# Moving the VectorE slabs of w_ada to other places in the weight stream of a gated trunk layer

**Trace summary.** How to read it: one execution, slowest core, us unless ns; L and a number is a source line. 1 busy time by engine, 2 the same in 40 slices (tenths; PEclk the granted TensorE clock), 3 DMA queues, 4 the chain that set the end, 5 groups by cost and what they waited for, 6 DMA issues and landing times. The chain is left out here.

```text
span 2571.9 us, 39829 instructions
## 1 busy us (share of the span) xinstructions
PE 2420.3 (94%) x16288; PEld 2204.3 (86%) x16288; DVE 1750.2 (68%) x2128; ACT 1034.1 (40%) x1109; POOL 181.0 (7%) x155
## 2 busy tenths in 40 slices
PE   5699999999998999889899979989999999999998
PEld 3478799887898898889799979989788899888998
DVE  2647777778777787898677767657867555444544
ACT  3233343333443454444344433433534444444443
POOL 1000413133133000000000000000000000000000
PEclk9899999999999999999999989999999999999999
DMA  9878777878877775545366648657778656555552
GB/s 323 306 251 302 250 274 260 297 260 291 284 270 242 272 253 169 171 160 187 128 213 212 214 149 289 200 196 262 248 259 285 206 181 198 195 184 179 190 178 104
DMA packets 296989, 584.56 MB, mean 227 GB/s; under 512 B 10324, under 2 KB 35412, under 8 KB 295316
## 3 DMA queue, kind: packets, MB, share of 16 engines
q1 hardware_dynamic: 291408, 559.98, 63.9%
q0 software_dynamic: 4144, 22.28, 2.4%
q10 hardware_dynamic: 1300, 0.35, 0.1%
HBM read 569.98 MB, written 12.58 MB: 227 GB/s over the span
## 5 line engine op out<-in xcount | busy, mean ns | idle before, releaser
L862 DVE TENSOR_TENSOR wlo<-raw,whi 128x1024 fp32r<-128x1024 f32 x800 | 983.4, 1271 | 597.2 <-ACT whi L487 594.5
L487 ACT ACTIVATE whi<-raw 128x1024 fp32r<-128x1024 f32 x800 | 803.4, 1052 | 1209.6 <-PE gps L294 1172.4
L294 PE MATMUL gps<-whi,hs 128*128 128x512 f32 (+1 forms) x2816 | 874.6, 389 | 35.2 <-DVE wlo L862 28.1
L294 PE MATMUL gps<-hs,whi 128*128 128x256 f32 x3584 | 665.8, 288 | 46.1 <-DVE wlo L862 19.8
L294 PEld LDWEIGHTS gps<-whi,hs 128*128 128x128 f32 x2816 | 531.8, 189 | 144.2 <-DVE wlo L862 31.1
L294 PEld LDWEIGHTS gps<-hs,whi 128*128 128x128 f32 x3584 | 566.9, 195 | 58.8 <-issue 32.0
L294 PE MATMUL gps<-wlo,hs 128*128 128x512 f32 (+1 forms) x1408 | 544.8, 387 | 0.0
L294 PE MATMUL gps<-ffs,whi 128*128 128x256 f32 x2752 | 501.9, 285 | 10.8 <-DVE wlo L862 10.8
L294 PE MATMUL gps<-hs,wlo 128*128 128x256 f32 x1792 | 511.2, 285 | 0.0
L294 PEld LDWEIGHTS gps<-ffs,whi 128*128 128x128 f32 x2752 | 431.6, 193 | 12.8 <-DVE wlo L862 12.4
L294 PE MATMUL gps<-ffs,wlo 128*128 128x256 f32 x1376 | 390.5, 284 | 0.0
(11 more groups left out here) (246 smaller groups left out, 1204.2 us busy)
## 6 DMA issues: line engine op xcount, KB each, us to landing
raw<-in_w_ffn_in_dram SPq DMA_DIRECT2D x160, 1024.0 KB
raw<-in_w_ada_dram SPq DMA_DIRECT2D x112, 1024.0 KB
raw<-in_w_in_dram SPq DMA_DIRECT2D x80, 1024.0 KB
raw<-in_w_ffn_out_dram SPq DMA_DIRECT2D x56, 1024.0 KB
pre<-in_w_ada_dram SPq DMA_DIRECT2D x32, 1024.0 KB, 14.2
raw<-in_w_ffn_out_dram SPq DMA_DIRECT2D x40, 768.0 KB
raw<-in_w_a_proj_dram SPq DMA_DIRECT2D x16, 1024.0 KB
raw<-in_w_b_glu_dram SPq DMA_DIRECT2D x32, 512.0 KB
```

What stands on the lines that cost most here:

```text
L294: return pe.matmul(out, lhsT, rhs, start=start, stop=stop, skip_group_check=True)
L487: act.activation(whi[:, mpos % SPLIT, h, :], raw[:, pos % RING, h, :], ACT.Copy).then_inc(hi_ready, 1)
L862: ins = dve.tensor_tensor(wlo[:, mpos % SPLIT, h, :], raw[:, pos % RING, h, :], whi[:, mpos % SPLIT, h, :].bitcast(F32), ALU.subtract)
```

**Timings so far.**

| | before |
|---|---|
| median of 3 runs | 2571.0 us (2570.41 to 2572.89) |
| profiled execution, its own time | 2574.49 us |
| its span | 2571.9 us |
| TensorE busy, share of the span | 2420.3 us, 94% |
| VectorE busy | 1750.2 us, 68% |
| ScalarE busy | 1034.1 us, 40% |
| moved by DMA | 584.56 MB, mean 227 GB/s |
| mean granted TensorE clock | 0.977 |

**Reference program.**

```python
c_act = jax.nn.silu(c)                              # c: (1, 2048)
mods = (c_act @ w_ada + b_ada)[:, None, :]          # w_ada: (2048, 9 * 2048)
(sh1, sc1, g1, sh2, sc2, g2, sh3, sc3, g3) = jnp.split(mods, 9, axis=-1)
h = modulate(x, norm_ffn1, sh1, sc1)                # x: (1, 256, 2048)
x = x + 0.5 * g1 * swiglu(h, w_ffn1_in, w_ffn1_out) # D_FF 5504
h = modulate(x, norm_mix, sh2, sc2)
z, xbc, dt_raw, u, gates = jnp.split(h @ w_in, ...)
gate_a, gate_b = jnp.split(gates, 2, axis=-1)
p_a = ssd_mixer(xbc, z, dt_raw, ...) @ w_a_proj
glu_a, glu_g = jnp.split(gelu(s5_mixer(u, ...)) @ w_b_glu, 2, axis=-1)
merged = sigmoid(gate_a) * p_a + sigmoid(gate_b) * (glu_a * sigmoid(glu_g))
x = x + g2 * (merged @ w_out)
h = modulate(x, norm_ffn2, sh3, sc3)
x = x + 0.5 * g3 * swiglu(h, w_ffn2_in, w_ffn2_out)
return rms_norm(x, norm_final)
```

**Patch.** In phases with n of 4 or more, one w_ada group in a body, and no norm just ahead, the four w_ada slabs now stand behind slabs 3 and 4 of the first group and slabs 2 and 3 of the second. The two phases that follow a norm and carry w_ada slabs (`u`, and the first `in` phase of the second feed-forward) are marked `fresh` and keep the old places; so does the last `out` phase of the first feed-forward, which carries two groups. Changed are 19 bodies with 76 of the 112 slabs that go through the ring: both `in` phases (4 and 5 bodies) and the first `out` phase (2) of the first feed-forward, `gate_a`, `gate_b`, `a_proj` and `w_out` (2 each).

```diff
-                 narrow=False, start=0, gate=None, last=False, side=False, q0=0, norm=None, early=False):
+                 narrow=False, start=0, gate=None, last=False, side=False, q0=0, norm=None, early=False, fresh=False):
@@ class Phase, __init__
         for t in range(4):
             if self.ada == 2:
                 places[t + 1], places[n + t + 1] = [("ada", 0, t)], [("ada", 1, t)]
+            elif self.ada and n >= 4 and not fresh:
+                places[(2, 3, n + 1, n + 2)[t]] = [("ada", 0, t)]
             elif self.ada:
                 places.setdefault(n + (t if n >= 4 else t // 2), []).append(("ada", 0, t))
@@ plan
-            Phase("in", win, 0, NT, 4, "pair", "h", True, pair=FF),
+            Phase("in", win, 0, NT, 4, "pair", "h", True, pair=FF, fresh=True),
@@ plan
-        + [("gemm", Phase("u", "w_in", OFF_U, NT, 1, "copy", "h", True, side="u")),
+        + [("gemm", Phase("u", "w_in", OFF_U, NT, 1, "copy", "h", True, side="u", fresh=True)),
```

**After the run.** New time over old: 1.0118, so slower.

| | before | after |
|---|---|---|
| median | 2571.94 us (2570.41 to 2573.40) | 2602.88 us (2599.94 to 2603.80) |
| ratio, 95% interval | | 1.0118 (1.0101 to 1.0136) |
| profiled span | 2571.9 us | 2598.2 us |
| TensorE busy | 2420.3 us | 2428.0 us |
| VectorE busy | 1750.2 us | 1767.1 us |

The account below looks back on a forecast made before the run. The prediction took TensorE to bound the kernel where the change acts. It counted 4 of 9.0 us of waits as saved and nothing gained or lost elsewhere: 2571.0 - 4.0 = 2567.0 us, within 2561.5 to 2574.0 us.

Parts of the forecast that it names:

- where TensorE waits: Changed phases of the first feed-forward: TensorE waited 9.0 us in all, ten times, for VectorE's low part.
- gate_a to w_out have nothing to win: From gate_a to a_proj and around w_out: TensorE busy 213.00 of 213.00 and 100.00 of 100.00 us, so no gain.
- The way to a slower time that the prediction named: gate_a, gate_b: w_ada slabs delay mixer side work, 3.11 us in each of 4 bodies, 12.4 us, giving 2579.4; slower 0.13.
- a looser order has fewer waits: Changed bodies: spacing out four 5.46 us pairs of low part and w_ada slab gives VectorE slack; TensorE's waits shrink.
- The 4 us that the prediction took as saved: First feed-forward's changed phases: 4 of TensorE's 9.0 us of waits saved; at the very best all 9.0 us.
- So the waits should shrink, but not vanish, since the slow low parts stay.: First feed-forward: waits fall from 9.0 us by 4; slow low parts, such as 5.36 instead of 2.35 us, stay.

**Why the prediction was wrong.**

It forecast 2567.0 us, 4 us faster, within 2561.5 to 2574.0 us; the kernel took 2602.88 us, 30.9 us slower.

**The main cause** is that GpSimd's table builds and VectorE's w_ada slabs now run at the same time. GpSimd waits for the end of a w_ada group and then builds a table in 9 to 12 us, or two in about 21 us. In the old order mostly weight slabs follow such an end, and VectorE has some 2 us of idle time in each slab's turn; in the new order the first two w_ada slabs of the next body stand there. A w_ada slab (four operations of 128x512) takes VectorE 3.11 us alone, and 12 of 36 took 4.1 to 7.7 us after the change, where 2 of 36 took 5.2 us before; a low part (the two subtractions that TensorE awaits for each slab of weights) takes 2.35 us alone and up to 5.9 us beside GpSimd. The pair, 5.46 us against TensorE's 5.44 us a slab, becomes over 11 us (5.91 + 5.47), and TensorE runs out of low parts: it waited for them for 28.1 us in place of 9.0 us. With GpSimd's products left out, the new order took 2550.89 us and the old one 2554.72 us. With the same products begun earlier (the first at 247.02 us, where the w_ada group ended at 259.48 us), the new order took 2565.44 us, against 2573.82 us for the kernel before. And the old order, with the products moved onto its w_ada slabs, took 2616.09 us. So neither the order nor GpSimd's work makes the loss, but their meeting.

**Right: where TensorE waits, and that gate_a to w_out have nothing to win.** Nor did they lose: with the new places in those four phases alone the kernel took 2573.16 us against 2574.06 us, ratio 0.9996 (0.9986 to 1.0006). The way to a slower time that the prediction named, w_ada slabs holding up the mixer's side work in gate_a and gate_b (12.4 us), did not come: from gate_a to a_proj TensorE was busy in 213.00 of 213.00 us in both kernels.

**Right, but small: a looser order has fewer waits.** Without GpSimd's products, TensorE's waits between 250 and 700 us were 0.5 us in the new order and 2.7 us in the old one. The 4 us that the prediction took as saved were a choice, not a reading.

**Wrong: "So the waits should shrink, but not vanish, since the slow low parts stay."** This is the step that failed. The prediction had seen a low part take 5.36 us "while GpSimd was at work", and took that slowness as given and tied to the low parts; what GpSimd would do to w_ada slabs in their new place it put at nothing, without a reason. The slowness belongs to a time, the 9 to 22 us after the end of a w_ada group, and hits low parts and w_ada slabs alike. The change moved two slabs of about 3 us into that time. The trace of before shows what sets it: GpSimd's first build began after a wait of 250.31 us for `mods`, the sum that ends a w_ada group. The waits went from 9.0 to 28.1 us. The three long ones, 5.5, 6.8 and 5.4 us, are in the three bodies that follow an end with two builds.

**Left out: what a long wait costs behind it.** From the end of the second w_ada group that goes through the ring to the end of the eleventh, the changed kernel took 28.2 us longer. Of these, 19.1 us are waiting and 9.1 us are clock: TensorE's work there was 446.19 us and had been 437.12 us. After a wait of 5.46 us the matrix products ran for about 4.4 us at a granted clock of 0.50, the 1.2 GHz level. Four such pieces hold 18.3 us of TensorE's work, and half of that, 9.15 us, is what the half speed costs. The kernel before, with waits of at most 1.7 us here, kept 1.00. The Trainium skill, "TensorE: Matmul & The Clock Gate", section "Wait — 56ns, not 53.3ns?", gives matrix products of 512 columns a distance of 426.7 ns at the lower level; the trace agrees, with 0.42 us from 277.86 to 278.28 us.

**What to carry to other kernels.**

Before work moves to another place in an engine's order, ask which engines are active at the new place and what lets them start: here a wait on the end of a w_ada group kept GpSimd's products and VectorE's w_ada slabs mostly apart, and the new order undid that without touching it. A slow instruction in a trace should be laid beside the timelines of the other engines for the same microseconds, since its slowness can belong to the time and not to the instruction. And where such work has been moved, try moving the start of its neighbour as well: in this kernel the changed order with the builds begun earlier was 0.3% faster than the kernel before, where without that it was 1.2% slower.

**What the runs showed of the hardware.**

- VectorE and GpSimd slow each other on float32 work in SBUF. A low part (two subtractions of 128x1024) went from 2.35 to as much as 5.9 us, and the four operations of a w_ada slab from 3.11 to as much as 7.7 us (1.28 and 6.43 us, in the first `out` phase of the changed kernel). GpSimd's operations of 128x512 took 1.05 to 2.17 us in the same traces. The Trainium skill, "GPSIMD Engine Reference", section "Key points", says that GpSimd shares its SBUF interfaces with VectorE, with contention for VectorE instructions that have two SBUF inputs or run in a two-port mode. The trace agrees for the low part, which has two SBUF inputs. The multiplication by a scalar, 0.48 us alone, took 1.28 and 1.51 us beside GpSimd; in which mode it ran no run shows.
- Not every VectorE instruction was slowed. The gating product, which reads one of its inputs from PSUM, took its usual 1.22 us while GpSimd was at work from 252.42 to 254.50 us (the new order with the builds begun earlier):

```profile
252.40 1.22 DVE L932 TENSOR_TENSOR gated<-half,gps 128x1024 f32<-128x1024 f32 x1 [1.21 <-PE gps L296]
```

- What the same GpSimd work costs VectorE depends on where it falls. In the stretch of 435 to 492 us, VectorE was busy for about 314.5 us without the products, 348.9 us with them after the w_ada group in the old order, 356.6 us with them begun earlier in the new order, 366.3 us with them after the group in the new order, and 375.0 us with them on top of the old order's w_ada slabs.
- One wait of 5.46 us was enough for the granted clock to fall to 0.50, and it was back at 1.00 after about 4.4 us of work. The length of a wait alone did not decide it: in the changed kernel a wait of 1.86 us that ended at 551.08 us was followed by 3.4 us at 0.50, and one of 1.87 us that ended at 653.86 us was not.
